# Thirteen stage boundaries between dense products taken out of a three-block kernel

## What was changed

The products of a group get one common `nc.Block()`: two in the first block, three in the second, eight in the feed-forward network and four in the third, 17 products in 4 stages, so that 13 boundaries go. The 512-wide store tiles are allocated once for each group, four of them new and four in tiles of the late norm; the convolutions' output tile also lies in such a tile. A chained product's engines wait on semaphores instead: PE in `ff2` for the parts of the hidden layer as they are written (`fresh`), SP for the previous product's banks and stores before an `aside`, ACT for its last products. ACT still waits at the end of each storing product until its stores have landed. The arithmetic is the same. Cut to its core:

```diff
+def out_tiles(core, ctx, name, late):
+
+    tiles = [ctx.enter_context(core.nc.sbuf_tensor(f"{name}_out{b}", [P, HALF], F32))[:, :] for b in range(4)]
+    return tiles + [late.squares[2 + b // 2][:, b % 2 * HALF:(b % 2 + 1) * HALF] for b in range(4)]
...
-          weights=None, upcoming=None, function=ACT.Copy, aside=None, sums=None, late=None, source=None, brought_by=None):
+          weights=None, upcoming=None, function=ACT.Copy, aside=None, sums=None, late=None, source=None, brought_by=None,
+          block=None, out=None, fresh=None):
...
-        out = [ctx.enter_context(nc.sbuf_tensor(f"{name}_out{b}", [P, HALF if transposed else width], F32))
-               for b in range(nb)] if store else None
-        block = ctx.enter_context(nc.Block())
+        if store and out is None:
+            out = [ctx.enter_context(nc.sbuf_tensor(f"{name}_out{b}", [P, HALF if transposed else width], F32))[:, :]
+                   for b in range(nb)]
+        chained = block is not None
+        block = block or ctx.enter_context(nc.Block())
 
         @block.sync
         def _(sp):
             def load(it, j, p):
                 weights.load(sp, at, w, width, b0, it)
             if aside:
+                if chained:
+                    for b in range(8):
+                        sp.wait_ge(stored[b], at[f"stored_{b}"])
+                        sp.wait_ge(emptied[b], at[f"emptied_{b}"])
                 aside.sync(sp, True)
...
+                        if fresh and it == 0 and b < 2:
+                            fresh(pe, k, b)
...
+            if chained:
+                for b in range(8):
+                    a.wait_ge(product[b], at[f"product_{b}"])
...
+        full = whole.enter_context(nc.sbuf_tensor("hidden_full", [P, HALF], F32))
+        block = whole.enter_context(nc.Block())
         for quarter in range(4):
-            ctx = whole.enter_context(ExitStack())
-            full = ctx.enter_context(nc.sbuf_tensor(f"hidden{quarter}_full", [P, HALF], F32))
...
-                  late=late if quarter == 0 else None)
+                  late=late if quarter == 0 else None, block=block)
             core.counts.add("hidden_steps", 48)
+            ready = [core.counts.of(f"emptied_{b}") for b in range(4)]
+
+            def fresh(pe, k, half):
+                b = 2 * (k % 2) + half
+                pe.wait_ge(core.sem(f"emptied_{b}"), ready[b] - 3 + k // 2)
             dense(core, f"ff2_{quarter}", hidden, d["w_ff2"], 4 * quarter, 4, 256, empty=add_to_residual(core, x), empties=1,
-                  weights=weights, upcoming=(d["w_ff1"], 4 * quarter + 4, 256) if quarter < 3 else upcoming)
-            ctx.close()
+                  weights=weights, upcoming=(d["w_ff1"], 4 * quarter + 4, 256) if quarter < 3 else upcoming,
+                  block=block, fresh=fresh)
...
-            with ExitStack() as c2:
-                late = LateNorm(core, c2, "norm1", x, gain(NORM_W), *h, source=d["xT"])
-                dense(core, "cols1p", h, d["w1_cols"], 0, 10, 256, d["cols1"], 0, True,
-                      weights=weights, upcoming=(d["w1_rows"], 0, 512), late=late)
+            late = LateNorm(core, c, "norm1", x, gain(NORM_W), *h, source=d["xT"])
+            out = out_tiles(core, c, "first", late)
+            short = ShortConvolution(core, c, late.squares[0])
+            block = c.enter_context(nc.Block())
+            dense(core, "cols1p", h, d["w1_cols"], 0, 10, 256, d["cols1"], 0, True,
+                  weights=weights, upcoming=(d["w1_rows"], 0, 512), late=late, block=block, out=out)
             dense(core, "rows1p", h, d["w1_rows"], 0, 4, 512, d["rows1"], 0, False, empties=0, weights=weights,
-                  function=(ACT.Copy, ACT.Copy, ACT.Silu, ACT.Silu), aside=ShortConvolution(core, c))
+                  function=(ACT.Copy, ACT.Copy, ACT.Silu, ACT.Silu), aside=short, block=block, out=out)
...
-            with ExitStack() as c2:
-                late = LateNorm(core, c2, "norm2", x, gain(MIX_G), *h, first=gain(FINAL_W))
-                dense(core, "cols2p", h, d["w2_cols"], 0, 3, 256, d["cols2"], 0, True,
-                      weights=weights, upcoming=(d["w2_cols"], 3, 256), late=late)
-
+            late = LateNorm(core, c, "norm2", x, gain(MIX_G), *h, first=gain(FINAL_W))
+            out = out_tiles(core, c, "second", late)
+            convolution = Convolution(core, c, x, par, late.squares[0])
+            block = c.enter_context(nc.Block())
+            dense(core, "cols2p", h, d["w2_cols"], 0, 3, 256, d["cols2"], 0, True,
+                  weights=weights, upcoming=(d["w2_cols"], 3, 256), late=late, block=block, out=out)
             dense(core, "gates2p", h, d["w2_cols"], 3, 2, 256, d["cols2"], CONV + RW, True, empties=0, function=ACT.Sigmoid,
-                  weights=weights, upcoming=(d["w2_rows"], 0, 512))
+                  weights=weights, upcoming=(d["w2_rows"], 0, 512), block=block, out=out)
             dense(core, "rkv2p", h, d["w2_rows"], 0, 3, 512, d["cols2"], RKV, True, empties=0,
-                  weights=weights, aside=Convolution(core, c, x, par))
+                  weights=weights, aside=convolution, block=block, out=out)
...
-                    with ExitStack() as c4:
-                        late = LateNorm(core, c4, "norm3", x, gain(G_PRE), *h, first=gain(FINAL_G))
-                        dense(core, "cols3p", h, d["w3_cols"], 0, 8, 256, d["cols3"], 0, True,
-                              weights=weights, upcoming=(d["w3_rows"], 4, 512), late=late)
+                    late = LateNorm(core, c3, "norm3", x, gain(G_PRE), *h, first=gain(FINAL_G))
+                    out = out_tiles(core, c3, "third", late)
+                    block = c3.enter_context(nc.Block())
+                    dense(core, "cols3p", h, d["w3_cols"], 0, 8, 256, d["cols3"], 0, True,
+                          weights=weights, upcoming=(d["w3_rows"], 4, 512), late=late, block=block, out=out)
                     dense(core, "rows3b", h, d["w3_rows"], 4, 2, 512, d["rows3"], VB, False,
-                          weights=weights, upcoming=(d["w3_rows"], 0, 512))
+                          weights=weights, upcoming=(d["w3_rows"], 0, 512), block=block, out=out)
                     dense(core, "rows3v", h, d["w3_rows"], 0, 4, 512, d["rows3"], VA, False, empties=0,
                           function=ACT.Gelu_apprx_tanh, weights=weights, upcoming=(d["w3_rows"], 6, 512), sums=sums,
-                          aside=Residual(core, x))
+                          aside=Residual(core, x), block=block, out=out)
                     dense(core, "rows3z", h, d["w3_rows"], 6, 2, 512, d["rows3"], ZB, False, empties=0, function=ACT.Silu,
-                          weights=weights, upcoming=(d["w3_cols"], FIRST_TRIPLE, 256))
+                          weights=weights, upcoming=(d["w3_cols"], FIRST_TRIPLE, 256), block=block, out=out)
```

More of the change, by code:

```diff
@@ L319, in empty_bank @@
                 total = sums[:, b, it:it + 1] if sums is not None else None
-                nc.scalar.activation(out[b][:, :], acc, function[it] if isinstance(function, tuple) else function,
+                nc.scalar.activation(out[b], acc, function[it] if isinstance(function, tuple) else function,
                                      accum_out=total).then_inc(emptied[b], 1)
             else:
-                nc.vector.tensor_copy(out[b][:, :], acc).then_inc(emptied[b], 1)
+                nc.vector.tensor_copy(out[b], acc).then_inc(emptied[b], 1)
         def empty_late(v, it, b):
@@ L331, in empty_late @@
                 v.wait_ge(stored[b], it * 16 + at[f"stored_{b}"])
-                ins = nc.vector.tensor_tensor(out[b][:, :], acc, scale, ALU.mult)
+                ins = nc.vector.tensor_tensor(out[b], acc, scale, ALU.mult)
             ins.then_inc(emptied[b], 1)
@@ L341, in store_bank @@
                 to = dst[b * P:(b + 1) * P, ds(it * width + d0, width)]
-            a.dma_start(to, out[b][:, :]).then_inc(stored[b], 16)
+            a.dma_start(to, out[b]).then_inc(stored[b], 16)
         @block.vector
@@ L1253, with __init__ @@
     CHUNKS, TAPS = 6, 4
-    def __init__(self, core, ctx):
-        self.core = core
+    def __init__(self, core, ctx, out):
+        self.core, self.y = core, out
         sb = lambda n, shape: ctx.enter_context(core.nc.sbuf_tensor(f"short_{n}", shape, F32))
-        self.taps = sb("taps", [P, self.CHUNKS, self.TAPS + 1])
-        self.x, self.y = sb("in", [P, self.TAPS - 1 + SEQ]), sb("out", [P, SEQ])
+        self.taps, self.x = sb("taps", [P, self.CHUNKS, self.TAPS + 1]), sb("in", [P, self.TAPS - 1 + SEQ])
     def sync(self, sp, first):
@@ L1281, in emptied @@
                 a.dma_start(self.x[:, self.TAPS - 1:], d["cols1"][XBC + (c + 1) * P:XBC + (c + 2) * P, :]).then_inc(loaded, 16)
-            core.nc.scalar.activation(self.y[:, :], self.y[:, :], ACT.Silu,
+            core.nc.scalar.activation(self.y, self.y, ACT.Silu,
```

(19 more changed lines are left out.)

## What the kernel has to compute

```python
def first_block(x, ...):
    h = rms_norm(x, norm_w[i])
    c = split_columns(h @ w_in[i])            # 1024 -> many columns
    ...
def second_block(x, ...):
    h = rmsnorm(x, norm_mix_g[l])
    p = h @ w_in[l]
    ...
    x = x + jnp.concatenate([y_rwkv, y_conv], axis=-1) @ w_out[l]
    h = rmsnorm(x, norm_mlp_g[l])
    x = x + jnp.square(jax.nn.relu(h @ w_ff1[l])) @ w_ff2[l]
...
def hybrid_layer(x, w_in, ...):               # third block
    h = rms_norm_3(x, g_pre)
    proj = h @ w_in
    ...
    return x + rms_norm_3(m @ w_o, g_post)
```

## The kernel as it stood

| what | value |
|---|---|
| runs of the kernel | 4945.42, 4952.93, 4956.08 us, median 4952.93 us |
| profiled execution, its own time | 4949.35 us |
| its span | 4947.4 us |
| mean granted TensorE clock | 0.932 |
| PE busy | 4315.8 us, 87% |
| DVE busy | 1857.7 us, 38% |
| ACT busy | 1335.4 us, 27% |
| POOL busy | 1088.4 us, 22% |

### Its profile

How to read it: one execution, slowest core, us unless ns; L and a number is a source line. 1 busy time by engine, 2 the same in 40 slices (tenths; PEclk the granted TensorE clock), 3 DMA queues, 4 the chain that set the end, 5 groups by cost and what they waited for, 6 DMA issues and landing times. The chain is left out here.

```text
span 4947.4 us, 55759 instructions
## 1 busy us (share of the span) xinstructions
PE 4315.8 (87%) x21602; PEld 3528.5 (71%) x21602; DVE 1857.7 (38%) x3257; ACT 1335.4 (27%) x2341; POOL 1088.4 (22%) x544
## 2 busy tenths in 40 slices
PE   8997888869983888669999999999899999956897
PEld 6886666757772777456887887888688888845675
DVE  3031565662475665225234234000033333345432
ACT  3120322342213444312000003112143444442121
POOL 2220001241231655211222221221111111122320
PEclk9997999969996999889999999999999999968898
DMA  3233101221323110211111112332243342265422
GB/s 118 100 137 84 35 18 43 76 94 35 137 94 130 37 39 25 82 43 38 57 43 51 44 43 77 113 130 81 87 100 89 107 108 82 82 207 160 143 82 81
DMA packets 277875, 412.06 MB, mean 83 GB/s; under 512 B 52853, under 2 KB 187894, under 8 KB 272122
## 3 DMA queue, kind: packets, MB, share of 16 engines
q1 hardware_dynamic: 206010, 298.36, 19.7%
q10 hardware_dynamic: 69424, 105.53, 5.9%
q0 software_dynamic: 2192, 4.80, 0.4%
HBM read 285.66 MB, written 122.95 MB: 83 GB/s over the span
## 5 line engine op out<-in xcount | busy, mean ns | idle before, releaser
L136 POOL TENSOR_TENSOR weights_wlow<-weights_raw,weights_whigh 128x1024 fp32r<-128x1024 f32 (+1 forms) x236 | 668.0, 2852 | 2582.0 <-ACT weights_whigh L127 2582.0
L260 PE MATMUL acc<-h_high_half,weights_whigh 128*128 128x512 f32 x1440 | 566.3, 393 | 81.0 <-POOL weights_wlow L136 69.2
L127 ACT ACTIVATE weights_whigh<-weights_raw 128x1024 fp32r<-128x1024 f32 (+1 forms) x236 | 267.4, 1163 | 1294.0 <-PE acc L260 653.2
L260 PE MATMUL acc<-h_high_half,weights_wlow 128*128 128x512 f32 x1440 | 564.3, 392 | 0.0
L260 PE MATMUL acc<-h_low_half,weights_whigh 128*128 128x512 f32 x1440 | 564.3, 392 | 0.0
L260 PEld LDWEIGHTS acc<-h_high_half,weights_whigh 128*128 128x128 f32 x1440 | 273.2, 190 | 142.7 <-POOL weights_wlow L136 70.9
L3158 PE MATMUL acc<-h_high_half,weights_whigh 128*128 128x512 f32 x768 | 332.3, 433 | 0.0
L263 PE MATMUL acc<-weights_whigh,h_high_half 128*128 128x512 f32 x768 | 303.4, 395 | 13.9 <-PEq L189 13.9
L260 PEld LDWEIGHTS acc<-h_high_half,weights_wlow 128*128 128x128 f32 x1440 | 273.4, 190 | 56.5
L260 PEld LDWEIGHTS acc<-h_low_half,weights_whigh 128*128 128x128 f32 x1440 | 272.7, 189 | 57.3
L3158 PE MATMUL acc<-h_low_half,weights_whigh 128*128 128x512 f32 x768 | 302.9, 394 | 0.0
(11 more groups left out here) (526 smaller groups left out, 8094.7 us busy)
## 6 DMA issues: line engine op xcount, KB each, us to landing
weights_raw<-w_cols SPq DMA_DIRECT2D x94, 512.0 KB, 4.9
weights_raw<-w_ff SPq DMA_DIRECT2D x64, 512.0 KB, 3.8
weights_raw<-w_rows SPq DMA_DIRECT2D x30, 1024.0 KB, 7.2
att<-gated_result_sb SPq DMA_DIRECT2D x96, 130.0 KB, 2.3
weights_raw<-w_out SPq DMA_DIRECT2D x24, 512.0 KB, 3.8
cols<-cols1p_out ACTq DMA_DIRECT2D x40, 256.0 KB, 2.1
rows<-rows1p_out ACTq DMA_DIRECT2D x32, 256.0 KB, 2.6
x<-x_here SPq DMA_DIRECT2D x2, 4096.0 KB, 14.4
```

The lines of the kernel that those rows point to most:

```text
L127: self.core.nc.scalar.activation(high[p][:, half * (KC // 2):(half + 1) * (KC // 2), :], raw[half], ACT.Copy).then_inc(self.core.sem("roun ...
L136: self.core.nc.gpsimd.tensor_tensor(low[p][:, hs, :], raw[half], high[p][:, hs, :].bitcast(F32), ALU.subtract).then_inc(self.core.sem("wei ...
L260: mm = nc.tensor.matmul(core.acc[b][:, :], wt[p][:, k, c * P:(c + 1) * P], h[:, k, half * HALF:(half + 1) * HALF], start=first, stop=final)
```

## A guess before measuring

PE was taken to bound the four groups. Terms: 36.9 - 3.2 + 2 = 35.7 us, less about 1 for newly showing waits, so 4952.9 - 35 = 4918 us, range 4907 to 4930.

## On the chip

Change in run time: -1.2%.

The kernel after takes 4894.48 us, median of 4 runs (4893.03 to 4900.11), against 4954.51 us for the kernel before (4 runs); the ratio is 0.9883, 95% interval 0.987 to 0.9896.

What follows compares the result with a forecast made beforehand.

Steps and rivals of the forecast that it cites:

- The pauses on the path: At 13 boundaries between products: PE's waits for a stage's start, 36.9 us in all, lie on the path and go.
- refilling PE: After each removed pause: refilling PE may cost a few tenths each, some 2 us in all, which also go.
- The feared opposite: In two groups, colliding loads, stores and copy make POOL's late weight parts outgrow the gain: near 4965 us; slower given 0.03.
- The boundary that gives nearly nothing: Second block, before the third product: PE arrives 3.5 us earlier but waits 3 us longer for POOL's weight part; 3.2 subtracted.
- The 1 us for waits that newly show: In the merged groups: about 1 us taken off the gain for waits newly showing, though semaphore waits should already be met.
- a margin of over 4 us: ff1 to ff2: ff2's first two banks need the last hidden parts over 4 us after ff1's last product; DVE needs 2.6.

## Review

### Why the prediction fell short of the gain

The main cause of the outcome is that 13 pauses of TensorE between dense products went, and with them the half-clock stretches that followed nine of them. The kernel went from 4954.5 to 4894.5 us. By the traces the pauses were 39.0 us and the slow matmuls behind them 20.1 us; 5.7 us of this went back at one boundary.

- **The pauses on the path.** The prediction counted 36.9 us of waits for a stage's start and 2 us for refilling PE. Right: the spacings of the matmuls give 39.0 us, and none of the semaphore waits put in their place showed on PE. The feared opposite, POOL's late weight parts growing by more than the boundaries gave, did not come: PE's waits for them went from 69.2 to 76.1 us, nearly all of it at one boundary.
- **What follows a pause: the step that failed.** The prediction priced a pause at its length and "a few tenths each" for refilling PE; it had no term for slower matmuls behind it. The pauses let the granted clock fall from 2.4 to 1.2 GHz. After the third block's first boundary 14 matmuls fitted into 5.9 us where 27 fit without the pause. Over all boundaries this was 20.1 us, over half as much as the pauses; without it the measured time would lie inside the stated range. It was measured by itself: with every barrier kept and ten of the pauses filled with 12 useless matmuls, the old kernel took 4937.2 us beside 4956.6 (a gain of 10 to 25 us by the ratio's interval), and the slow time behind these boundaries fell from 19.8 to 1.1 us. With a pause but no barrier, the matmuls behind it ran at half pace too. The sign had been in the profile before: matmuls of 628 ns and more beside a median of 389, and PE busy for 395 ns on the mean in the row products, whose every stage began behind a pause.
  The Trainium skill, page "TensorE: Matmul & The Clock Gate", section "HAM oscillation — how this bites in real kernels", says that idle gaps of TensorE between bursts bring its clock down to half; the trace agrees, with 0.50 granted behind 3.5 us of idle PE.
- **The boundary that gives nearly nothing.** The mechanism was right: POOL's subtraction runs 26 us beside the second block's convolution and ends 4.4 us behind it in both kernels, and PE waits for it, now 18.3 instead of 11.6 us. Only the size was off: 3.2 us were counted as lost, and 5.7 were, as the clock's part went too. With this one barrier put back in the new kernel, 3.5 us at the barrier came back and the wait for POOL fell to 12.5 us, so the place took 19.9 us as against 20.2; the ratio to the old kernel, 0.9884 beside 0.9883, agrees, but its interval alone could not tell this from the 6 us of a full price.
- **The 1 us for waits that newly show.** None showed at the boundaries, but the reason given held only in part. DVE's last hidden part was counted as 2.6 us of work against a margin of over 4 us. In the new kernel POOL slows it, as told below, and it is ready 7.0 us after ff1's end. PE didn't wait because ff2 touches this part some 10 us after ff1's end, so that the step came out right owes something to luck. With PE made to wait for the whole hidden layer at once the kernel took 4933.8 us.
- **Not foreseen and outside the changed code.** In the differential attention a 3.8 us standstill of DVE, with a clock fall behind it, is in the old kernel and not in the new, worth 5.8 us. The half-clock stretch at this place is in both kernels that have the old code (the old one and the one with filled pauses) and in none of the four that have the new, by one profiled execution of each. Why is open; nothing was tried on it.

Added up, 20.1 of clock, less 2.5 more given back, and 5.8 in the attention and 1 of waits that didn't come are 24.4 us. The forecast gain was 35; by the medians 60 came, 25 more, and by the spans of the profiled executions 56, 21 more. The close agreement with the 25 is partly chance, as 3 us of the traces' difference stand at many small places that nobody explained.

### What to carry to other kernels

Price a pause of TensorE by its length and by the matmuls behind it: compare their spacing and the granted clock with those of an undisturbed stretch. In the old kernel a pause of over 3 us cost another 1.5 to 2.9 us in nine of ten cases, and one of 1.35 us nothing. Before counting a gain, look for the next wait on something that does not move with the engine, as here a subtraction held up by a convolution. A consumer that asks for a producer's last parts last, instead of waiting for the whole, is what kept the merged feed-forward stages free of waits: asking for the whole at once cost 39 us.

### What the runs showed of the hardware

Whether a pause of about 3.3 us brings the clock down varied: in the feed-forward network it happened behind three of four such pauses in two kernels, but not the same three (not the fourth in the old kernel, not the third in the new one with these stages put back).

Twelve useless matmuls in each of ten waits that happen anyway took 19.4 us off the median: they kept the clock up, and the next product started at most 0.05 us later after its predecessor's last matmul. Only at the boundary before the convolution was the gain lost again, to the next wait for POOL.

DVE and POOL slow each other. The kernel after, timeline of DVE and POOL, where an ff1 ends without a barrier, with the same two steps undisturbed ahead of it:

```profile
2673.93 0.43 DVE L3708 CAST hidden_high<-hidden_full 128x512 fp32r<-128x512 f32 x1
2674.39 0.69 DVE L3710 TENSOR_TENSOR hidden_low_late<-hidden_full,hidden_high 128x512 fp32r<-128x512 f32 x1
...
2679.26 4.93 POOL L142 TENSOR_TENSOR weights_wlow<-weights_raw,weights_whigh 128x1024 fp32r<-128x1024 f32 x2 [16.88 <-ACT weights_whigh L133]
2679.38 2.57 DVE L3708 CAST hidden_high<-hidden_full 128x512 fp32r<-128x512 f32 x1
2681.98 2.77 DVE L3710 TENSOR_TENSOR hidden_low_late<-hidden_full,hidden_high 128x512 fp32r<-128x512 f32 x1
```

The cast takes 2.57 us instead of 0.43 and the subtraction 2.77 instead of 0.69, each about as long as one of POOL's two instructions. In the convolution it is the other way round, and POOL's 4.5 us become 26. The Trainium skill, page "SBUF — State Buffer", section "SBUF: two separate sides", says that the two share a port pair which one of them holds for its whole instruction while the other is blocked; the durations agree at the end of ff1. In the convolution they show more: POOL's one instruction was held up past some thirty of DVE's, each started 0.66 us after the one before, and ended only 4.4 us after the last of them. Why POOL didn't get in between two of them is open. The barrier had kept the two apart at the end of each ff1; merging the stages brought them together, and only the order in which ff2 reads the hidden layer kept this off the path.
